# Moving a convolution's LayerNorm and the w_out load ahead in the attention loop, and turning and weighing probabilities one step later

## The edit

STAT goes from 18 to 9, so that the sums of the norm stand at steps 10, 12, 14 and 16 and the scaling starts at step 19. ACT makes a product of channels 128 to 255 in every step and no longer in every second one. PE turns probabilities three steps and weighs V four steps behind the logits, and ACT's copies follow. `w_out` is loaded in three parts: the rows of the attention once the masks of tiles 7 to 4 have been read, those of the convolution in two later parts. The product with `w_out` takes the convolution's blocks in reverse order. On PE the index products, the projections and the attention stand in one branch body. CONV_BESIDE changes only for the branch that isn't taken here.

```diff
--- before.py
+++ after.py
@@ -53,10 +53,10 @@
 CAP = 192
 GMAX = CAP // 32
 CONV_FIRST, CONV_PER_ROTATION = {False: 0, True: 4}, {False: (0, 0), True: (4, 3)}
-CONV_BESIDE = {False: 4, True: 1}
+CONV_BESIDE = {False: 7, True: 1}
 SECOND_PRODUCTS = (1, 1, 2)
 STEPS = NT * PAIRS
-STAT = 18
+STAT = 9
 P_RING = 4
 GLU_AFTER_TALLY = [4, 8, 11, 15, 19, 22, 26, 29]
 FIRST_PRODUCT_TALLY = 9
@@ -267,7 +267,8 @@
         s_csg = sem("conv_sigmoid")
         s_uo = sem("conv_branch_ready")
         s_ident = sem("identity_bf16")
-        s_wout = sem("w_out_loaded")
+        s_wout = sem("w_out_of_attention_loaded")
+        s_woutc = sem("w_out_of_convolution_loaded")
         s_kis = sem("eps_ready")
         s_zero = sem("zero_rows_ready")
         s_zeroed = sem("spare_rows_zeroed")
@@ -842,10 +843,12 @@
                 if t < NT:
                     if t % 4 == 0:
                         pe.wait_ge(s_uo, CC * (1 + t // 4))
+                    if t == 0:
+                        pe.wait_ge(s_woutc, 32)
                     for n in range(2):
-                        for k in range(CC):
+                        for k in reversed(range(CC)):
                             last = nc.tensor.matmul(wo_banks(t)[:, n, :], mix(k, t), wout[:, k, 512 * n:512 * n + 512],
-                                                    start=False, stop=(k == CC - 1))
+                                                    start=False, stop=(k == 0))
                     last.then_inc(s_wo, 1)
                 if t >= 1:
                     router(t - 1)
@@ -1321,9 +1324,14 @@
             sp.dma_start(w_vkq[1], win[:, :, C_K:C_K + 512]).then_inc(s_w["k"], 16)
             sp.dma_start(w_vkq[2], win[:, :, C_Q:C_Q + 512]).then_inc(s_w["q"], 16)
 
-            sp.wait_ge(s_mx, NT * HEADS)
+            wout_src = w_out[0].rearrange("(k p) n -> p k n", p=P)
+            sp.wait_ge(s_mx, 2 * PAIRS * (NT - CC))
             sp.wait_ge(s_dconv, 16 * (TAPS - 1))
-            sp.dma_start(wout, w_out[0].rearrange("(k p) n -> p k n", p=P)).then_inc(s_wout, 16)
+            sp.dma_start(wout[:, CC:KD, :], wout_src[:, CC:KD, :]).then_inc(s_wout, 16)
+            sp.wait_ge(s_mx, 2 * PAIRS * (NT - 1))
+            sp.dma_start(wout[:, 1:CC, :], wout_src[:, 1:CC, :]).then_inc(s_woutc, 16)
+            sp.wait_ge(s_mx, 2 * PAIRS * NT)
+            sp.dma_start(wout[:, 0:1, :], wout_src[:, 0:1, :]).then_inc(s_woutc, 16)
             moe_sync(sp)
 
         @block.scalar
@@ -1513,17 +1521,16 @@
 
                 second_rest = second_products(sum(SECOND_PRODUCTS[r % 3] for r in range(2 * NT)))
                 for i in range(STEPS + 5):
-                    if i >= 4 and i % PAIRS == 3 and i // PAIRS >= 1:
-                        t = tile_of(i - PAIRS)
-                        act.wait_ge(s_pv, i // PAIRS * PAIRS)
+                    if i > PAIRS and i % PAIRS == 0:
+                        t = tile_of(i - PAIRS - 1)
+                        act.wait_ge(s_pv, i - PAIRS)
                         nc.scalar.activation(aT[:, :, t * P:t * P + P], ps[:, 6, :].rearrange("p (a b) -> p a b", b=P), ACT.Copy
                                              ).then_inc(s_aT, 1)
-                    if 2 <= i < STEPS + 2:
-                        copy_turned(i - 2)
+                    if 3 <= i < STEPS + 3:
+                        copy_turned(i - 3)
                     if i < STEPS:
                         exponentials(i)
-                    if i % 2 == 0:
-                        next(second_rest, None)
+                    next(second_rest, None)
                     if i == STAT + 3:
                         squares(0)
                     if i == STAT + 6:
@@ -1607,32 +1614,32 @@
                             if n == len(parts) - 1:
                                 mm.then_inc(s_idx, 1)
 
-            either(pe, causal_flag, index_products)
-
-            pe.wait_ge(s_w["gate"], 16)
-            pe.wait_ge(s_w["val"], 16)
-            pe.wait_ge(s_raw, U_V)
-            pe.wait_ge(s_relu, NT * HEADS)
-            for i in range(2 * CC):
-                m, n = i // 2, i % 2
-                if i >= 2:
-                    pe.wait_ge(s_gluc, 2 * (i - 1))
-                for w, bank in ((wbuf[1], 4 + i % 2), (wbuf[0], i % 2)):
-                    for k in range(KD):
-                        last = nc.tensor.matmul(ps[:, bank, :], w[:, k, m * P:m * P + P],
-                                                hnT[:, k, 512 * n:512 * n + 512], start=(k == 0), stop=(k == KD - 1))
-                last.then_inc(s_glu, 1)
-            pe.wait_ge(s_gluc, 4 * CC)
-            for i in range(3 * NT + 2):
-                if i % NT == 0 and i < 3 * NT:
-                    pe.wait_ge(s_w["vkq"[i // NT]], 16)
-                if i < 3 * NT:
-                    project(U_V + i, i % NT, w_vkq[i // NT], 512)
-                if i >= 2 and rotated(i - 2) is not None:
-                    r = rotated(i - 2)
-                    pe.wait_ge(s_rotB, r + 1)
-                    turn4(J_K + r, lambda a: rot[r % 2][:, a * P:a * P + P])
-            pe.wait_ge(s_ident, 1)
+            def projections():
+
+                pe.wait_ge(s_w["gate"], 16)
+                pe.wait_ge(s_w["val"], 16)
+                pe.wait_ge(s_raw, U_V)
+                pe.wait_ge(s_relu, NT * HEADS)
+                for i in range(2 * CC):
+                    m, n = i // 2, i % 2
+                    if i >= 2:
+                        pe.wait_ge(s_gluc, 2 * (i - 1))
+                    for w, bank in ((wbuf[1], 4 + i % 2), (wbuf[0], i % 2)):
+                        for k in range(KD):
+                            last = nc.tensor.matmul(ps[:, bank, :], w[:, k, m * P:m * P + P],
+                                                    hnT[:, k, 512 * n:512 * n + 512], start=(k == 0), stop=(k == KD - 1))
+                    last.then_inc(s_glu, 1)
+                pe.wait_ge(s_gluc, 4 * CC)
+                for i in range(3 * NT + 2):
+                    if i % NT == 0 and i < 3 * NT:
+                        pe.wait_ge(s_w["vkq"[i // NT]], 16)
+                    if i < 3 * NT:
+                        project(U_V + i, i % NT, w_vkq[i // NT], 512)
+                    if i >= 2 and rotated(i - 2) is not None:
+                        r = rotated(i - 2)
+                        pe.wait_ge(s_rotB, r + 1)
+                        turn4(J_K + r, lambda a: rot[r % 2][:, a * P:a * P + P])
+                pe.wait_ge(s_ident, 1)
 
             def attention(causal):
 
@@ -1688,13 +1695,13 @@
                                                 start=(c == 0), stop=(c == CC - 1))
                     last.then_inc(s_cvar if square else s_mean, 1)
 
-                for i in range(STEPS + 3):
+                for i in range(STEPS + 4):
                     if i < STEPS:
                         logits(i)
-                    if 2 <= i < STEPS + 2:
-                        turn_probs(i - 2)
-                    if 3 <= i:
-                        weigh_v(i - 3)
+                    if 3 <= i < STEPS + 3:
+                        turn_probs(i - 3)
+                    if 4 <= i:
+                        weigh_v(i - 4)
                     if i == STAT + 1:
                         pe.wait_ge(s_pconv, TAPS - 1)
                         pe.wait_ge(s_dconv, 16 * (TAPS - 1))
@@ -1712,7 +1719,12 @@
                         pe.wait_ge(s_cve, 1)
                         conv_stat(1, True)
 
-            either(pe, causal_flag, attention)
+            def index_to_attention(causal):
+                index_products(causal)
+                projections()
+                attention(causal)
+
+            either(pe, causal_flag, index_to_attention)
             moe_tensor(pe)
 
         @block.gpsimd
```

## The computation

```python
for l in range(DEPTH):
    hn = rmsnorm(h, norm_mix_g[l])
    proj = hn @ w_in[l]
    glu_val, glu_gate, q, k, v, qi, ki, wi = jnp.split(proj, cuts, axis=-1)
    u = glu_val * jax.nn.sigmoid(glu_gate)
    u = causal_depthwise_conv(u, conv_w[l], conv_b[l])
    u = jax.nn.silu(layernorm(u, conv_norm_g[l], conv_norm_b[l]))
    ...
    a = dsa_attention(q, k, v, qi, ki, wi, positions)
    h = h + jnp.concatenate([u, a], axis=-1) @ w_out[l]
    h = h + moe_ffn(rmsnorm(h, norm_ffn_g[l]), w_router[l], b_router[l], w_gate_up[l],
                    b_gate_up[l], w_down[l], b_down[l])
return rmsnorm(h, norm_final_g)
```

## Baseline

| | us |
|---|---|
| median of 3 runs (lowest, highest) | 2405.58 (2404.03, 2406.16) |
| the profiled execution: its own time | 2405.2 |
| its span from first to last instruction | 2403.4 |
| PE busy in the span | 2267.3 (94%) |
| DVE busy | 1180.7 (49%) |
| ACT busy | 579.4 (24%) |
| attention: first logits to the last copy of its output | 460.7 to 627.6 |
| product with w_out, PE's first instruction | 634.55 |

### Profiler output for the unedited kernel

The page is one execution under the profiler, slowest core; times in us unless marked ns, Lnnn a source line. Parts: engine busy times, 40 slices in busy tenths (PEclk is TensorE's granted clock), DMA queues, the critical chain, the costliest instruction groups (busy, mean ns, idle before and its releaser), DMA issues.

```text
span 2403.4 us, 39001 instructions
## 1 busy us (share of the span) xinstructions
PE 2267.3 (94%) x15618; PEld 1917.9 (80%) x15618; DVE 1180.7 (49%) x2973; ACT 579.4 (24%) x1221; POOL 564.3 (23%) x532
## 2 busy tenths in 40 slices
PE   7899999889698899999999999999999999999992
PEld 5434444465354898999999999999999999999992
DVE  6499999865534445334333433433334333343333
ACT  4268812386311111111111111111111111111112
POOL 0003512210000233323322322323223222232310
PEclk9899999899799899999999999999999999999996
DMA  6110105531421998898998988879879788796833
GB/s 184 36 36 1 71 0 88 94 59 25 143 98 73 360 363 297 307 326 304 314 311 290 319 302 308 313 270 321 288 271 326 265 305 302 254 329 241 296 129 150
DMA packets 237983, 526.84 MB, mean 219 GB/s; under 512 B 35200, under 2 KB 39680, under 8 KB 237760
## 3 DMA queue, kind: packets, MB, share of 16 engines
q1 hardware_dynamic: 207888, 449.07, 53.9%
q0 software_dynamic: 29904, 75.14, 10.8%
HBM read 474.48 MB, written 33.95 MB: 212 GB/s over the span
## 4 chain that ended last, share of the span: by engine, by line
PE 86%; DVE 9%; ACT 3%; issue 2%; DMA 1%; DVEq 0%; SPq 0%; ACTq 0%
PE ps L917 42%; PE ps L925 21%; PE ps L1566 7%; PE ps L1622 5%; PE ps L838 2%; PE ps L847 2%; DVE arena L1865 2%; PE ps L1652 1%; PE ps L1666 1%; PE ps L881 1%; PE ps L1679 1%; PE ps L1687 1%; ACT arena L1493 1%; DMA arena<-in_w_out 1%; DVE arena L1261 1%
## 5 line engine op out<-in xcount | busy, mean ns | idle before, releaser
L917 PE MATMUL ps<-arena 128*128 128x128 f32 (+8 forms) x8192 | 1032.6, 288 | 3.9 <-issue 3.9
L917 PEld LDWEIGHTS ps<-arena 128*128 128x128 f32 x8192 | 1015.7, 191 | 9.2 <-issue 4.0
L925 PE MATMUL ps<-arena 128*128 128x128 f32 (+8 forms) x4096 | 508.9, 286 | 0.0
L925 PEld LDWEIGHTS ps<-arena 128*128 128x128 f32 x4096 | 505.9, 191 | 0.0
L1160 DVE TENSOR_SCALAR arena<-ps,arena 128x128 f32<-128x128 f32 (+8 forms) x256 | 93.8, 367 | 560.7 <-PE ps L917 560.5
L684 POOL DMA_INDIRECT h_scratch<-arena x151 | 162.9, 1079 | 828.4 <-DVE arena L1151 797.7
L752 ACT ACTIVATE arena<-arena 128x128 f32<-128x128 f32 (+8 forms) x256 | 82.6, 323 | 957.3 <-DVE arena L1160 957.3
L1566 PE MATMUL ps<-arena 128*128 128x512 f32 (+1 forms) x640 | 239.5, 532 | 3.7 <-DVE arena L297 2.5
L1144 DVE STREAM_TRANSPOSE arena<-arena 128x320 f32<-128x320 f32 (+2 forms) x128 | 62.7, 491 | 338.2 <-ACT arena L761 337.6
L666 POOL DMA_INDIRECT arena<-xn_scratch,arena x151 | 144.7, 958 | 326.1 <-DVE arena L1002 228.4
L1566 PEld LDWEIGHTS ps<-arena 128*128 128x128 f32 x640 | 110.5, 192 | 118.2 <-issue 112.9
(11 more groups left out here) (283 smaller groups left out, 1758.0 us busy)
## 6 DMA issues: line engine op xcount, KB each, us to landing
arena<-in_w_gate_up SPq DMA_DIRECT2D x126, 2048.0 KB, 14.6
arena<-in_w_down SPq DMA_DIRECT2D x32, 4096.0 KB, 16.0
arena<-arena POOLq DMA_DIRECT2D x30, 512.0 KB, 5.0
arena<-in_w_in SPq DMA_DIRECT2D x6, 2048.0 KB, 8.1
arena<-in_x SPq DMA_DIRECT2D x16, 512.0 KB, 6.3
xn_scratch<-arena SPq DMA_DIRECT2D x9, 512.0 KB, 2.6
h_scratch<-arena SPq DMA_DIRECT2D x9, 512.0 KB, 3.6
arena<-in_w_out SPq DMA_DIRECT2D x1, 4096.0 KB, 12.9
```

Of the source, the lines that this page charges most:

```text
L917: last = nc.tensor.matmul(ps[:, j % 3, a * CAP:a * CAP + w], w_gu[j // 4][:, k, a, c:c + P], xgT[:, k, 0:w], start=(k == 0), stop=(k == KD ...
L925: return nc.tensor.matmul(ps[:, 3 + f % 4, 0:w], w_dn[it.down][:, k, P * f:P * f + P], hT[:, k, 0:w], start=(k == 0), stop=(k == FJ - 1))
```

## Forecast, written ahead of the run

PE was taken as over 90% busy before attention's last steps, its work unchanged. The terms -13 - 4.5 + 12 + 9 - 2 = +1.5 us were within what could be resolved, so no change: 2406 us, range 2395 to 2416.

## Timing with the edit

The edit cost 0.51% of the run time.

The changed kernel takes 2417.83 us (median of 5 runs, 2416.22 to 2419.26), against 2405.58 us before: 12.25 us or 0.51% slower, ratio 1.0051 with a 95% interval of 1.0041 to 1.0062.

A forecast was written before the change was run, and what follows sets the result against it.

The forecast's parts named there:

- PE waits for a chain of DMAs at step 10: At step 10 PE must see all 30 accumulating DMAs, the last landing at about 537 us: costs 8 to 11 us.
- the tail: Attention's last steps, 605 to 627 us, take about 10 us without DVE's scaling: 13 us less.
- The longer lag: In attention, its effect disappears in PE's DMA wait, no term; faster case, PE works through the scaling: 2398 us.
- The scaling moved into steps 19 to 22: DVE's reciprocal (6.55 us) and the rest (some 10) come back there; PE runs one or two steps ahead: costs about 12 us.
- Products on ACT that no longer fall in steps 11 to 19: Later attention steps no longer hold these products on ACT: 2 us less.
- The w_out load: After attention, 7.6 us of PE's wait goes, but x's addition stays 25 us behind the output copy: about 4.5 us less.

## Afterwards

### Why the prediction of no change was wrong

The forecast was 2406 us, no change, with a range from 2395 to 2416; the kernel took 2417.83, 0.51% more than before. The attention runs in 32 steps, numbered from 0; the norm's first sum stood behind step 19 before the change and stands behind step 10 after it. The terms of the forecast, each judged by runs:

**The main cause of the slower kernel: PE waits for a chain of DMAs at step 10.** The convolution's sum over channels needs all 30 accumulating DMAs of channels 128 to 255. They run one behind another, 5.5 us from issue to issue at best, and this chain, not ACT's products, now sets when the sum may start; before, the sum came nine steps later and found the channels ready. PE stood idle for 11.17 us and then ran the sum at 0.6 of its rate, 6.11 us for 3.70. With three taps and their DMAs left out, x was added 13.7 us earlier: this one wait is worth more than the whole measured loss of 12.25 us. With the norm put back behind step 19 and all else kept, the kernel took 2399.1 us, and x was added 15.9 us earlier than in the changed kernel: 12.3 us of that came up to step 11, the moved sum aside, with the wait and its slow clock; 3.0 us came in the steps 11 to 19, and 0.5 us is what the scaling costs more in the middle than in the tail.

I forecast 8 to 11 us for the wait, with the last DMA landing near 537 us. The step's end was 10.3 us late beyond the moved sum, but two errors met there, so the size is in part luck: the last DMA landed before 533.7, over 3 us sooner than forecast, as I had carried on at 6.1 us from issue to issue where the changed kernel mostly shows 5.5; and the sum ran 2.4 us slower, which I had not counted. The mechanism was right. The Trainium skill ("DMA: Bandwidth & Descriptors", "Rules for kernel authors") says to wait for the earlier DMA's semaphore before another access to bytes that an accumulating DMA writes; this kernel does so, and its trace shows that nothing overlaps: 26 of the 30 issues waited for the DMA before them.

**The slow clock behind the wait was left out.** From 525 to 538 us the granted clock was 0.50, where full is 1.00 (2.4 GHz) and half is 1.2 GHz, and the first sum behind the wait took 2.4 us more than its like. The Trainium skill ("TensorE: Matmul & The Clock Gate", "Part 1: The HAM clock gate") says that the throttled state is the default and activity releases it; the trace agrees, as the clock was 1.00 from 500 to 520 us, fell while PE stood idle, and the later sums took 3.70 us. The same happened once more where PE waited 4.77 us for x: eight transposes took 1.97 us for 1.04 and the 16 products behind them 7.78 us for 7.03, which is 1.7 of the 2.7 us by which the stretch from there to the end is longer than before.

**The longer lag does not disappear: this is the step that failed.** I said that the longer lag (PE turns probabilities three steps and weighs V four steps behind the logits, and no longer two and three) and an earlier start would vanish in the wait for the DMAs, so the lag had no term in the sum. But with the shorter lags put back, the norm left early, the kernel took 2408.53 us: the longer lag costs 9.3 us, and without it the time would have lain inside the range. The wait does swallow what PE has gained up to there (step 10's logits came 3.4 us earlier than before), but it gives nothing back for work that PE has put off: with the longer lag 40 products, one step's turning and weighing, about 3.3 us by their rows, stand behind the wait and not before it. The rest is in the steps of the scaling. The longer lag spares PE the waits for normalised probabilities, which were 8.1 us with the shorter lags; in return PE waits 18.1 us for ACT's copies against 9.0, and from step 19 to 28 its granted clock is 0.87 against 0.90. ACT takes the copies behind exponentials that DVE's scaling delays, and once behind the norm's own root. With ACT's copy of the output moved ahead of the exponentials, its waits fell from 7.8 to 0.4 us and the time to 2413.58 us, so 4.2 of the 9.3 us are that copy. For the other 5 the put-off products are the likeliest reason, which no run tried alone; the traces show 2.9 us of busy time for them, and the remainder is open. With the norm late the lag made no difference (2399.10 and 2399.04 us): there PE waits for DVE in the last steps, and the put-off work falls into that wait.

**The scaling moved into steps 19 to 22: right in size, but the lag decides whether it pays.** I gave it 12 us there and took 13 us off the tail. (The tail by my own numbers, 22 us down to about 10, was 12 us and not 13.) With the shorter lags the stretch from step 19 to 28 is 12.1 us longer than before, the sums aside, and that from step 28 to the last output copy 16.6 us shorter, a gain of 4.5 us. With the longer ones it is 15.6 us longer and 14.8 us shorter, a loss of 0.8 us. With the scaling cut to 8 columns the first stretch shrank by 11.4 us, so PE did not run ahead of it: in both places DVE holds up PE.

**Products on ACT that no longer fall in steps 11 to 19: wrong.** I took 2 us off. The stretch grew by 4.0 us beyond the sums, which is the largest miss of a single term. With the norm late and the shorter lags, where these products too are gone from it, it takes 36.7 us against 37.3 before, so their absence is worth 0.6 us. Of the growth 1.9 us went with the shorter lags. The rest fits the norm's own squares on ACT (2.18 us for four), which I had left out: they delay a copy for which PE waits 2.28 us at 576 us, and the 20 products behind it take 2.34 us where 20 like them take 1.31. No run took the squares alone.

**The w_out load: right.** I let 4.5 of the 7.6 us of wait count, since x's addition keeps its 25 us behind the last output copy, through sigmoids and 20 small loads. It kept 25.1 us, and the stretch from that copy to the first turning of h is 4.3 us shorter.

The sum in short: I forecast +1.5 us, and the two profiled executions differ by 13.5. Too low were the wait by 1.3 us, the steps 11 to 19 by 6.0, the scaling by 3.6, and the end by 2.7, for which I had no term; the tail came out 1.8 us better. With the shorter lags the kernel stands 2.6 us above the kernel before by the medians, near the +1.5, but there too errors of several us in single terms cancel (the tail gives 3.6 us more than forecast, the steps 11 to 19 cost 4.2 us more). The parts of the change other than the norm's place gain: with the norm back behind step 19 the kernel takes 2399.1 us, 0.27% less than before.

### What to carry to other kernels

Before a consumer is moved earlier, look up when its slowest producer ends if nothing else holds it, here 30 DMAs in a chain at 5.5 to 6 us each: a wait in an in-order engine stops all that its later instructions feed, and two other engines went idle with it. A deeper lag helps against the engine that it skips, but it also puts work off: ahead of a long wait such work would have been free, behind it it costs (here 40 products). And each step's work on the other in-order engines must be placed for it too; a copy that frees a bank should not stand behind work that waits for a third engine. When a load is taken off the path, the next wait behind it says how much of it counts: 7.6 us of wait gave 4.3.

### What the runs showed of the hardware

- The accumulating DMAs of 512 KB took 5.0 us from issue to landing in the median, and no less than 5.5 us from one issue to the next, as the instruction that issues one takes 1.2 us and waits for the landing of the one before; beside the attention's first steps of the kernel before the pace was 6.1 us, in the changed kernel mostly 5.5.
- A PE that waited 11.2 us ran its next sum in 6.11 us for 3.70, one that had waited 4.8 us its next eight transposes in 1.97 us for 1.04; the granted clock was 0.50 from 525 to 538 us and 0.57 from 668 to 670 us. With a wait of 2.5 us (the norm at step 18) the same transposes took 1.09 us.
